# Recurrence with products by halves of heads in separate banks, its group norm begun inside the recurrence, and the merge kept in PSUM

## What was changed

- Products of the block inverse (`f2`, `f4`, `f8`) and those applied to the right-hand sides (`b0`, `b1`, `b2`) are issued as two halves of two heads each, in two PSUM banks, with a completion each. VectorE takes them in two instructions of half the size.
- VectorE masks the first scores before the rest of the scores are complete. The role of two SBUF tiles is exchanged, so that a copy no longer waits for an unrelated product.
- The first chunk's part of the output (`within(0)`) is issued two steps earlier.
- In the last piece of group 1, the means and the gate products (`g2`) of the norm are placed between its steps; two of four column tiles are centred and squared there. The gate and `lnx_g`, `lnx_b` are applied before the inverse deviation is known, so that one multiplication and one addition are left behind it.
- The last pair of gates is spread between the norm's products. The replicated deviations, the normed result and the merged sum stay in PSUM. The first up round goes by column tiles as they come ready.

```diff
-def quarters(out, L, R, w=64):
-
-    for n in range(4):
+def quarters(out, L, R, w=64, heads=range(4)):
+
+    for n in heads:
         for r in halves:
             last = mm(out[r, n * w:(n + 1) * w], L[r, n * 64:(n + 1) * 64], R[r, n, :], start=True, stop=True)
     return last
 
 by_head = lambda ap: ap.rearrange("p (n c) -> p n c", n=4)
+
+LOW, HIGH = range(2), range(2, 4)
...
     elif step == 5:
-        st.wait(i + ".F8")
-        st.do(quarters(bank(B), F, by_head(O)), i + ".m")
+        st.wait(i + ".F8.0")
+        quarters(bank(B), F, by_head(O), heads=LOW)
+        st.wait(i + ".F8.1")
+        st.do(quarters(bank(B), F, by_head(O), heads=HIGH), i + ".m")
         st.do(quarters(bank(B + 2), O, by_head(F)), i + ".mt")
-        st.do(quarters(bank(B + 3), F, RHS[g], P), i + ".b0")
+        st.do(quarters(bank(B + 3), F, RHS[g], P, LOW), i + ".b0.0")
+        st.do(quarters(bank(B + 1), F, RHS[g], P, HIGH), i + ".b0.1")
     elif step == 6:
         st.wait(i + ".mt_")
-        st.do(quarters(bank(B + 1), D, by_head(DT)), i + ".m2t")
-        st.wait(i + ".q0")
-        st.do(quarters(bank(B + 3), DT, RHS[g], P), i + ".b1")
+        st.do(quarters(bank(B), D, by_head(DT)), i + ".m2t")
+        st.wait(i + ".q0.0")
+        st.do(quarters(bank(B + 2), DT, RHS[g], P, LOW), i + ".b1.0")
+        st.wait(i + ".q0.1")
+        st.do(quarters(bank(B + 3), DT, RHS[g], P, HIGH), i + ".b1.1")
     elif step == 7:
-        st.wait(i + ".m2t_", i + ".q1")
-        st.do(quarters(bank(B + 2), K, RHS[g], P), i + ".b2")
+        st.wait(i + ".m2t_", i + ".q1.0")
+        st.do(quarters(bank(B + 1), K, RHS[g], P, LOW), i + ".b2.0")
+        st.wait(i + ".q1.1")
+        st.do(quarters(bank(B), K, RHS[g], P, HIGH), i + ".b2.1")
     else:
-        st.wait(i + ".q2")
         for n in range(4):
             w, q = n // 2, n % 2
-            last = mm(PS[halves[w], B, q * P:(q + 1) * P], RHS[g][:, n, 0:64], ident, start=True, stop=True)
+            if q == 0:
+                st.wait(f"{i}.q2.{w}")
+            last = mm(PS[halves[w], B + 2, q * P:(q + 1) * P], RHS[g][:, n, 0:64], ident, start=True, stop=True)
         st.do(last, i + ".turn")
...
         st.settle()
         st.do(v.tensor_tensor(wqc(D), a, mask("sub16"), ALU.mult))
         st.do(v.tensor_tensor(wqc(DT), b[:, :, :, 0, :], mask("sub16T"), ALU.mult))
...
         st.do(v.tensor_tensor(wq(RB[g][:, 0]), b[:, :, :, 1, :], mask("lowT"), ALU.mult), i + ".dt")
+        st.wait(i + ".scores")
         st.do(v.tensor_tensor(wqc(K), k[:, :, :, 0, :], mask("strictT"), ALU.mult))
...
     elif step in (2, 3, 4):
-        name, b = (("2", 2), ("4", 2), ("8", 1))[step - 2]
-        st.wait(f"{i}.f{name}")
-        st.settle()
-        st.do(v.tensor_tensor(F, F, bank(B + b, 256), ALU.add), f"{i}.F{name}")
+        name = "248"[step - 2]
+        for h in range(2):
+            two = slice(128 * h, 128 * h + 128)
+            st.wait(f"{i}.f{name}.{h}")
+            if h == 0:
+                st.settle()
+            st.do(v.tensor_tensor(F[:, two], F[:, two], bank(B + 2 + h)[:, two], ALU.add), f"{i}.F{name}.{h}")
     elif step == 5:
-        st.wait(i + ".b0")
-        st.do(v.tensor_copy(RHS[g], by_head(bank(B + 3))), i + ".q0")
+        for h, b in enumerate((3, 1)):
+            st.wait(f"{i}.b0.{h}")
+            st.do(v.tensor_copy(RHS[g][:, 2 * h:2 * h + 2, :], by_head(bank(B + b))[:, 2 * h:2 * h + 2, :]), f"{i}.q0.{h}")
     elif step in (6, 7):
-        name, b = (("1", 3), ("2", 2))[step - 6]
-        st.wait(f"{i}.b{name}")
-        st.settle()
-        st.do(v.tensor_tensor(RHS[g], RHS[g], by_head(bank(B + b)), ALU.add), f"{i}.q{name}")
+        name, banks = (("1", (2, 3)), ("2", (1, 0)))[step - 6]
+        for h, b in enumerate(banks):
+            two = RHS[g][:, 2 * h:2 * h + 2, :]
+            st.wait(f"{i}.b{name}.{h}")
+            if h == 0:
+                st.settle()
+            st.do(v.tensor_tensor(two, two, by_head(bank(B + b))[:, 2 * h:2 * h + 2, :], ALU.add), f"{i}.q{name}.{h}")
...
-    if part == 4:
+
+    def within(c):
+        rc = halves[c]
         for q in range(2):
...
+    if part == 4:
+        st.do(within(1), f"y.in{t}.{g}")
...
@@ -2438,6 +2471,8 @@
             for w, b in enumerate(halves):
                 last = mm(PS[rows, B + w, q * 64:(q + 1) * 64], AT[b, j * P + r:j * P + r + 64], now[b, j * 64:(j + 1) * 64], start=True, stop=True)
         st.do(last, f"u.mm{n}.{g}")
+        if part == 2:
+            within(0)
...
+def gn_early_pe(st, step):
+    if step == STATE - 1:
+        st.wait("ry3.0")
+        gn_mean(st, 0)
+    elif step == STATE:
+        gn_mean(st, 1)
+    elif step == STATE + 1:
+        st.wait("g2")
+        gn_gate(st, 0)
+    elif step == STATE + 2:
+        gn_gate(st, 1)
+    elif step == STATE + 4:
+        st.wait("gn.xc0")
+        gn_gate(st, 2)
+    elif step == STATE + 5:
+        st.wait("gn.xc1")
+        gn_gate(st, 3)
...
+def gn_gated(st, j):
+    st.wait(f"gn.sq{j}", f"rw.g{j}", "rk.in")
+    st.settle()
+    st.do(v.scalar_tensor_tensor(out=T(18 + j), in0=T(18 + j), scalar=vec("lnx_g", j), in1=bank(GATED[j]), op0=ALU.mult, op1=ALU.mult))
+    st.do(v.scalar_tensor_tensor(out=T(30 + j), in0=T(30 + j), scalar=vec("lnx_b", j), in1=bank(GATED[j]), op0=ALU.add, op1=ALU.mult))
...
+        if (t, g) == (TT - 1, 1) and step in (STATE, STATE + 1):
+            gn_centre(st, step - STATE)
+        if (t, g, step) == (TT - 1, 1, STATE + 2):
+            gn_gated(st, 0)
+            gn_gated(st, 1)
...
     drained(st, e)
-    for j in range(4):
-        st.do(mm(bank(4 + j), ones64, T(26 + j), start=True, stop=True), f"gn.mean{j}")
-    st.wait("g2")
-    for j in range(4):
-        st.do(mm(bank(j), T(0)[:, j * P:(j + 1) * P], T(13), start=True, stop=True), f"rw.g{j}")
-    for j in range(4):
-        st.wait(f"gn.sq{j}", f"gn.xc{j}")
-        last = mm(PS[32 * j:32 * j + 32, 4, :], PAIRS, T((1, 2, 3, 12)[j]), start=True, stop=True)
-    st.do(last, "gn.var")
-    gates_pe(pe, st, 7)
-    st.wait("gn.inv")
-    for j in range(4):
+    gn_mean(st, 2)
+    gn_mean(st, 3)
...
+
+    variance(0)
+    variance(1)
+    st.wait("gn.xc2")
+    st.wait_ge(split_done, gate_unit(7) + 1)
+    for k in range(4):
+        gate(0, k)
+    variance(2)
+    st.do(variance(3), "gn.var")
+    for k in range(4, KT):
+        gate(0, k)
+    st.wait_ge(split_done, gate_unit(7) + 2)
+    for k in range(3):
+        gate(1, k)
+    st.wait("gn.inv")
+    replicate(0)
+    replicate(1)
+    gate(1, 3)
+    replicate(2)
+    gate(1, 4)
+    replicate(3)
+    for k in range(5, KT):
+        gate(1, k)
...
+    st.do(a_.activation(SD[:, 0:1], cst("one"), ACT.Sqrt))
+    st.settle()
     st.wait("gn.var")
     st.do(a_.activation(SD[:], bank(4), ACT.Sqrt, bias=cst("epsx"), scale=1.0 / 64), "gn.std")
+    w_hi(act, st, gate_unit(7) + SPLIT)
+    for j in range(4):
+        st.wait(f"yb.{j}")
+        st.do(a_.activation(YH[:, 4 + j, :], bank(j), ACT.Copy), f"yb.hi{j}")
...
+    gn_centre(st, 2)
+    gn_centre(st, 3)
+    gn_gated(st, 2)
+    gn_gated(st, 3)
     st.wait("gn.std")
     st.do(v.reciprocal(SD[:], SD[:]), "gn.inv")
-    st.wait("rk.in")
+    st.settle()
+
+    def scaled(j):
+        st.wait(f"gn.rep{j}")
+        st.do(v.tensor_tensor(bank(j), T(18 + j), bank(j), ALU.mult))
+
+    def biased(j):
+        st.settle()
+        st.do(v.tensor_tensor(bank(j), T(30 + j), bank(j), ALU.add), f"yb.{j}")
+    scaled(0)
     for j in range(4):
-        x = T(18 + j)
-        st.wait(f"gn.rep{j}")
-        st.do(v.scalar_tensor_tensor(out=x, in0=x, scalar=vec("lnx_g", j), in1=bank((5, 4, 5, 4)[j]), op0=ALU.mult, op1=ALU.mult), f"gn.scaled{j}")
-        st.settle()
-        st.do(v.scalar_tensor_tensor(out=x, in0=x, scalar=vec("lnx_b", j), in1=T(30 + j), op0=ALU.add, op1=ALU.add))
-        st.settle()
-        st.do(v.tensor_tensor(x, x, bank(j), ALU.mult), f"yb.{j}")
+        biased(j)
+        if j < 3:
+            scaled(j + 1)
+        split_lo_tile(st, "yb", j, bank(j), YH[:, 4:8, :], YL[:, 4:8, :])
...
-split("yb", [T(18 + k) for k in range(4)], YH[:, 4:8, :], YL[:, 4:8, :], ready=lambda k: f"yb.{k}")
+
+MERGED = lambda k: bank(UP_BANK[4 + k // 2] + k % 2)
+
 def upb_pe(pe, st, e):
-    st.wait_ge(*reached("yb.ready"))
     for r in range(4, 8):
+        u = up_unit(r)
+        st.wait_ge(split_done, u + 1)
         if r == 7:
...
+            st.wait("merged.lo0", "merged.lo1")
+        steps = [(n, k) for k in range(4) for n in range(2)] if r == 4 else [(n, k) for n in range(2) for k in range(4)]
+        for n, k in steps:
+            if r == 4:
+                st.wait(f"yb.lo{k}")
+            c = slice((4 * n + k) * P, (4 * n + k + 1) * P)
+            last = unit_passes(bank(UP_BANK[r] + n), WH[:, u % SPLIT, c], WL[:, u % SPLIT, c],
+                               YH[:, 4 + k, :], YL[:, 4 + k, :], k == 0, k == 3)
+            if (n, k) == (0, 3):
+                st.do(last, f"up.first{r}")
...
```

(99 more changed lines are left out.)

53 lines of the change are left out of this document (29 added, 24 removed).

## The program it belongs to

```python
def _rwkv7_scan(r, w, k, v, kk, a): ...   # 8 heads of 64; a state of 64x64 for each head, token by token

def _rwkv_branch(p, ...):
    ...
    g = jax.nn.sigmoid(gl) @ g2
    y = _rwkv7_scan(r_h, heads(decay), k_h, v_h, kk, a_h)
    mean = jnp.mean(y, -1, keepdims=True)                      # over the 64 columns of each head
    var = jnp.mean(jnp.square(y - mean), -1, keepdims=True)
    y = ((y - mean) * lax.rsqrt(var + LNX_EPS)).reshape(B, S, RWKV_WIDTH) * lnx_g + lnx_b
    y = y + bonus.reshape(B, S, RWKV_WIDTH)
    return (y * g).astype(p.dtype)

merged = (jax.nn.sigmoid(p_ga) * (y_a @ w_up_a) + jax.nn.sigmoid(p_gb) * (y_b @ w_up_b))
mix = merged @ w_out
```

## The kernel as it stood

| | |
|---|---|
| time, median of 3 runs | 3468.47 us (3464.66 to 3469.29) |
| the profiled execution: time, span | 3464.38 us, 3462.6 us |
| granted TensorE clock, mean | 0.987 |
| busy share: PE, PEld, DVE, ACT, POOL | 95%, 77%, 39%, 35%, 38% |

### Its profile

The page is one execution under the profiler, slowest core; times in us unless marked ns, Lnnn a source line. Parts: engine busy times, 40 slices in busy tenths (PEclk is TensorE's granted clock), DMA queues, the critical chain, the costliest instruction groups (busy, mean ns, idle before and its releaser), DMA issues. The chain is left out here.

```text
span 3462.6 us, 40970 instructions
## 1 busy us (share of the span) xinstructions
PE 3305.0 (95%) x17376; PEld 2653.1 (77%) x17376; DVE 1335.4 (39%) x1942; ACT 1203.5 (35%) x1816; POOL 1330.1 (38%) x555
## 2 busy tenths in 40 slices
PE   8889999999999999999999879999999999999998
PEld 6678788887687788877777757888678778878886
DVE  8963421214434411222357453001374261133733
ACT  4443422224443322234434223222344432242332
POOL 4744244444253344433252013444334324414443
PEclk9999999999999999999999989999999999999999
DMA  4232122222132222223122022222222212202231
GB/s 155 80 104 86 55 98 97 98 98 91 55 116 79 72 96 96 97 91 106 55 94 92 3 90 84 97 95 94 91 98 98 80 49 95 94 31 98 98 122 67
DMA packets 83005, 302.48 MB, mean 87 GB/s; under 512 B 9060, under 2 KB 10888, under 8 KB 81928
## 3 DMA queue, kind: packets, MB, share of 16 engines
q1 hardware_dynamic: 78368, 280.55, 24.3%
q10 hardware_dynamic: 4456, 19.33, 1.5%
HBM read 290.39 MB, written 9.44 MB: 87 GB/s over the span
## 5 line engine op out<-in xcount | busy, mean ns | idle before, releaser
L3140 POOL TENSOR_TENSOR WL<-RW,WH 128x1024 fp32r<-128x1024 f32 x527 | 1294.4, 2459 | 2105.7 <-ACT WH L269 2105.2
L274 PE MATMUL PS<-XH,WH 128*128 128x512 f32 x2968 | 1169.9, 394 | 49.3 <-DVE XL L932 15.7
L275 PE MATMUL PS<-XL,WH 128*128 128x512 f32 x2968 | 1160.6, 391 | 0.0
L276 PE MATMUL PS<-XH,WL 128*128 128x512 f32 x2968 | 1160.1, 391 | 0.0
L269 ACT ACTIVATE WH<-RW 128x1024 fp32r<-128x1024 f32 x527 | 553.6, 1053 | 804.3 <-PE PS L276 698.6
L274 PEld LDWEIGHTS PS<-XH,WH 128*128 128x128 f32 x2968 | 560.5, 189 | 186.4 <-POOL WL L3140 34.0
L276 PEld LDWEIGHTS PS<-XH,WL 128*128 128x128 f32 x2968 | 560.4, 189 | 117.6
L275 PEld LDWEIGHTS PS<-XL,WH 128*128 128x128 f32 x2968 | 560.9, 189 | 116.8 <-issue 2.2
L274 PE MATMUL PS<-YH,WH 128*128 128x512 f32 (+1 forms) x928 | 351.2, 378 | 16.1 <-POOL WL L3140 7.4
L275 PE MATMUL PS<-YL,WH 128*128 128x512 f32 (+1 forms) x928 | 349.7, 377 | 0.0
L276 PE MATMUL PS<-YH,WL 128*128 128x512 f32 (+1 forms) x928 | 349.4, 377 | 0.0
(11 more groups left out here) (523 smaller groups left out, 3115.4 us busy)
## 6 DMA issues: line engine op xcount, KB each, us to landing
RW<-in_units SPq DMA_DIRECT2D x527, 512.0 KB, 3.3
spill<-X ACTq DMA_DIRECT2D x2, 2048.0 KB, 7.4
X<-in_xT SPq DMA_DIRECT2D x8, 256.0 KB, 5.8
A<-spill ACTq DMA_DIRECT2D x1, 2048.0 KB, 7.9
X<-spill ACTq DMA_DIRECT2D x4, 512.0 KB, 6.6
X<-spill ACTq DMA_DIRECT2D x1, 2048.0 KB, 7.9
out_T<-X ACTq DMA_DIRECT2D x4, 512.0 KB, 3.0
spill<-X ACTq DMA_DIRECT2D x1, 1536.0 KB, 5.1
```

The costliest lines, as they stand in the source:

```text
L274: mm(out, hi, xh, start=first, stop=False)
L275: mm(out, hi, xl, start=False, stop=False)
L276: return mm(out, lo, xh, start=False, stop=last)
L3140: nc.gpsimd.tensor_tensor(WL[:, u % SPLIT, :], RW[:, u % RAW, :], WH[:, u % SPLIT, :].bitcast(F32), ALU.subtract).then_inc(split_done, 1)
```

## A guess before measuring

TensorE was taken to bound the kernel (95% busy), waiting for evictions where the change acts. The terms 20 - 5 + 1.5 + 7 = 23.5 us took 3468.5 to 3445 us, range 3435 to 3455 us.

## On the chip

New time over old: 0.9884, so faster.

| | before | changed |
|---|---|---|
| time, median (lowest to highest), 4 runs each | 3468.36 us (3464.66 to 3469.29) | 3427.72 us (3424.3 to 3429.51) |
| the profiled execution: time, span | 3464.38 us, 3462.6 us | 3425.99 us, 3423.9 us |
| granted clock, mean | 0.987 | 0.989 |

The ratio is 0.9884, 95% interval 0.9866 to 0.9901: the kernel became 40.6 us faster, where 23.5 us were forecast, and the range of 3435 to 3455 us missed it.

A forecast was written before the change was run, and what follows sets the result against it.

The forecast's parts named there:

- What bounds the recurrence: Recurrence: TensorE, 95% busy overall, waits there for evictions; some 18 us idle over the 132 us in which both groups run.
- What the change takes of it: Recurrence: earlier mask and halved products remove most waits, more small VectorE instructions eat part; 7 us net gain.
- the mask's term: Recurrence: the mask released by the first scores removes most of the 3.7 us wait and its twin in the other group.
- The lonely tail and the clock: End of group 1 alone: moved norm products lengthen it, the clock may stay low; 5 us back.
- The serial chain of the norm: Norm's first product to end of first up round: earlier replication and a round of 12 us; 20 us less.
- The merge: Last merge, behind the up rounds: going by single tiles gives 1.5 us.
- The strongest way to the other side: Solves and tail: doubled VectorE instructions lengthen handovers, about 2 us a solve, norm products delay the state chain; 3472 us.

## Looking back

### Why the prediction was right in direction and too small

The main cause of the 40.6 us is the recurrence, which gave 19.3 us: TensorE's idle time in it fell from 18.1 to 2.0 us, by products in halves and by masks that begin earlier. Behind it the shorter chain of the norm gave 16.6 us and the merge 6.2 us. By stages, the forecast of 20 - 5 + 1.5 + 7 us stands against 16.6 - 1.0 + 6.2 + 19.3 us.

**What bounds the recurrence: right.** The step was that TensorE, 95% busy in the whole kernel, waits inside the recurrence for evictions, the instructions that bring its results from PSUM to SBUF. Its idle time there was 18.1 of 127.7 us before and is 2.0 of 108.4 us after.

**What the change takes of it: wrong, and this is the main miss.** The step was 7 us net: the earlier mask removes most of two waits of 3.7 and 3.5 us, the halves of products remove most of waits of 2.9 us, and additional VectorE time of 0.9 us for each of eight solves (block inverse and right-hand sides of one piece and group) eats a part. The mask alone fills such a sum, so the halves were put at about nothing. Measured: 19.3 us, the largest of the four terms. With the recurrence put back to its old form in the changed kernel the time rose to 3449.0 us and this stage from 108.4 to 128.1 us. With only the mask late again the stage was 8.1 us longer, so the mask's term was right. With only the halved products and their VectorE instructions made whole again it was 9.7 us longer: this is the term that was mis-sized. Of the 9.7 us, 5.0 us are idle time of TensorE (7.0 against 2.0 us), more than the one row of 2.9 us that was counted, and 4.7 us are busy time (111.1 against 106.4 us), which stands in no row of waits. The additional VectorE time is real (66.6 against 60.9 us busy, some 0.7 us a solve) and did not lengthen the stage: VectorE had idled for half of it, and the second instruction of a pair runs while TensorE already uses the first one's result. The 18.1 us of TensorE's idle time in the profile before were near the gain, but no bound on it, since 3.2 of the 19.3 us came out of busy time. Halves inside one PSUM bank were not tried, so what the separate banks give by themselves stays open.

The Trainium skill, "Perfetto Trace Analysis", section "Matmuls", advises to rotate independent groups of matmuls through different PSUM banks so that the evacuation of one overlaps the matmuls of the next. The trace agrees for products as small as these: idle time ahead of VectorE's addition fell from 1.28 to 0.48 us with the halves in two banks. The page "PSUM — Partial Sum Buffer" of the Trainium skill, section "PSUM bank collisions raise a hardware error", states that two engines may not use one bank in the same quadrant at a time, even at different addresses; no run here shows it.

**The lonely tail and the clock: wrong in size.** The step gave 5 us back, for products of the norm that lengthen the last steps of group 1, where it runs alone, and for a clock that stays low. This tail grew by 1.0 us against before (10.4 against 9.4 us), and its clock was 1.00, where before it was 0.73. With the means and gate products put wholly behind the recurrence in the changed kernel, the tail was 2.7 us shorter and the stage behind it 6.7 us longer. But in that trace the tail's clock was 0.80. The tail took 7.7 us, where the same steps took 6.9 us at 1.00 in the kernel before with only the recurrence changed, and the first two means took 3.76 us instead of 1.88 us. By an estimate from these rows some 2.7 of the 4.0 us between the two kernels are the clock, so that filling the gaps gave some 1.3 us. Whether the products in the tail keep the clock up is not shown. It was 1.00 in the five traces that have them there, and 0.73, 0.80 and 1.00 in the three that don't.

The low clock before cost about 5 us in all, if full clock is taken from other kernels' rows. The four means had taken 6.08 us, against 3.70 us at full clock in the kernel before with the new recurrence alone, and the first up round 8.2 us, where the rounds of the changed kernel end 5.44 us apart (2024.43 and 2029.87). The round's share stands behind the 7.29 us in which TensorE idled for the split result, and went with them. Of all this the prediction had counted 1.2 us, in the two means that it removed at their old length.

**The serial chain of the norm: right in mechanism, somewhat too large.** The step was that 20 us go between the norm's first product and the end of the first up round, with the replication 10.5 us behind the first mean and that round's end 12 us behind the replication. The replication began 11.7 us behind, and the round ended some 13.5 us later (2024.43 - 5.44 - 2005.49). Up to the end of the second round 16.6 us were gained, about 5 us of them by the clock. The 7.3 us of TensorE's wait for the split result are gone.

**The merge: much too small.** The step gave it 1.5 us, for single tiles. From the end of the second up round on, 6.2 us were gained. The trace before has a wait of TensorE for the last merged tile that the prediction left out:

```profile
PE PS L274 <- DVE A L2007: 4.4, 1, 4.4
```

Behind it the clock was 0.69 from 2073 to 2078 us, which cost some 1.5 us more by an estimate from that level. With the merged sum in SBUF and all else as changed, 3.9 us of the 6.2 us went: additions and subtractions on two SBUF operands stretched from 0.69 to as much as 2.90 us beside GpSimd's splitting of the weights, and TensorE waited 3.3 us for them. The trace before had the same sign, additions of 2.17 us at 2054.11 and 2059.45 us. The rest, 2.3 us, would be the single tiles, the earlier release of banks and the clock; it was not taken apart.

**The strongest way to the other side** (the doubled instructions lie on the path and lengthen each handover, and the norm's products delay the state chain by their length at half clock) fell: the kernel with whole products, which has fewer instructions, was the slower one, and the tail grew by 1.0 us at full clock.

### What to carry to other kernels

Where a chain of small products alternates with evictions, take TensorE's idle time in that stage as a first size of the gain (18.1 us here, where 19.3 us came), and look whether the evicting engine has idle time of its own: where it had, splitting each product and its eviction into two halves in separate banks paid even though it doubled the evictions (0.86 us for a pair against 0.69 us, and yet 9.7 us less in all). Start work at the first result it needs, not at the last of a group that is signalled together. And keep an operand in PSUM where VectorE would otherwise read two from SBUF beside a busy GpSimd.

### What the runs showed of the hardware that I had not expected

- The granted clock of nearly the same lonely tail (the same recurrence steps, no norm products among them) was 0.80 in one kernel and 1.00 in another; the first two means behind it took 3.76 us in the one, all four 3.70 us in the other. Before the change it was 0.73. These are single traces, so it is open whether the kernel or the execution decides. A difference of 2 to 3 us between such kernels need not be the edit's.
- VectorE's additions on two SBUF operands took 0.69 us alone and 2.17 us beside a GpSimd instruction of 2.48 us; the subtraction took 2.90 us beside one of 2.49 us. They ended about 0.55 us after it.
- The same instructions ahead of the recurrence brought it to 1872.2 us in one trace and to 1876.3 us in another, 4 us apart, as much as some effects sought here: stages had to be compared from a mark of their own. A part of it is the clock: from 1850 to 1872 us it was 1.00 in the first and 0.92 in the second, and from 1100 to 1150 us 1.00 and 0.97.
